# Adding the last expert pass from SBUF with one-hot products on TensorE, with the overflow branch ahead of that pass

**Profile.** The page is one execution under the profiler, slowest core; times in us unless marked ns, Lnnn a source line. Parts: engine busy times, 40 slices in busy tenths (PEclk is TensorE's granted clock), DMA queues, the critical chain, the costliest instruction groups (busy, mean ns, idle before and its releaser), DMA issues.

```text
span 1373.5 us, 32115 instructions
## 1 busy us (share of the span) xinstructions
PE 1241.5 (90%) x13648; PEld 948.9 (69%) x13648; DVE 646.0 (47%) x1458; ACT 393.7 (29%) x828; POOL 471.6 (34%) x396
## 2 busy tenths in 40 slices
PE   7988899989999999999999999987989999898850
PEld 6878689879978987987997897876874333333310
DVE  2848854245246235525624625456665422212128
ACT  2234134225223423422522342232202112211113
POOL 1615682263236237325423624724210121111100
PEclk9999999999999999999999999996689999999985
DMA  8896636934843873693485275269076999999967
GB/s 261 277 245 191 207 110 217 285 102 159 275 154 109 249 246 109 205 289 110 156 272 160 94 253 166 68 200 76 20 315 253 398 418 416 416 416 416 390 226 316
DMA packets 218007, 317.28 MB, mean 231 GB/s; under 512 B 15476, under 2 KB 188224, under 8 KB 209272
## 3 DMA queue, kind: packets, MB, share of 16 engines
q1 hardware_dynamic: 205256, 277.42, 60.2%
q10 hardware_dynamic: 6272, 20.88, 4.7%
q0 software_dynamic: 6336, 16.92, 3.2%
HBM read 294.93 MB, written 26.48 MB: 234 GB/s over the span
## 4 chain that ended last, share of the span: by engine, by line
PE 75%; DVE 8%; DMA 7%; issue 4%; SPq 2%; ACT 2%; POOL 0%; POOLq 0%; DVEq 0%; ACTq 0%
PE psum L1929 20%; PE psum L1925 9%; PE psum L2707 8%; PE psum L2257 7%; PE psum L2118 4%; PE psum L2730 4%; DMA arena<-in_exp_w 4%; PE psum L1869 3%; DMA y_d<-arena 2%; PE psum L1887 2%; PE psum L2044 2%; PE psum L2046 1%; DVE arena L1494 1%; PE psum L2164 1%; DMA arena<-y_d 1%
## 5 line engine op out<-in xcount | busy, mean ns | idle before, releaser
L1929 PE MATMUL psum<-arena 128*128 128x256 f32 (+3 forms) x1536 | 310.7, 356 | 3.3 <-issue 3.3
L1929 PEld LDWEIGHTS psum<-arena 128*128 128x128 f32 x1536 | 254.5, 194 | 32.6 <-issue 4.0
L2707 PE MATMUL psum<-arena 128*64 128x512 f32 (+1 forms) x800 | 164.9, 630 | 14.4 <-DMA arena<-in_exp_w 13.7
L1925 PE MATMUL psum<-arena 128*128 128x128 f32 x1152 | 140.1, 282 | 3.6 <-DVE arena L1327 3.6
L1925 PEld LDWEIGHTS psum<-arena 128*128 128x128 f32 x1152 | 135.8, 197 | 6.4 <-issue 5.8
L1494 DVE COPY_PREDICATED arena<-arena,psum 128x128 f32<-128x128 int32 x280 | 85.3, 305 | 111.7 <-PE psum L2118 104.7
L2707 PEld LDWEIGHTS psum<-arena 128*64 128x64 f32 (+1 forms) x800 | 50.7, 137 | 111.8 <-issue 108.8
L880 POOL TENSOR_TENSOR arena<-arena 128x768 f32<-128x768 f32 (+1 forms) x32 | 59.1, 1848 | 194.8 <-ACT arena L1120 194.8
L2257 PE MATMUL psum<-arena 128*128 128x256 f32 x512 | 116.5, 386 | 1.1 <-ACT arena L1203 1.1
L2257 PEld LDWEIGHTS psum<-arena 128*128 128x128 f32 x512 | 97.9, 194 | 14.7 <-ACT arena L1203 1.5
L2508 POOL DMA_INDIRECT y_d<-arena x22 | 22.0, 1002 | 209.3 <-DVE arena L2631 209.0
(11 more groups left out here) (427 smaller groups left out, 2027.4 us busy)
## 6 DMA issues: line engine op xcount, KB each, us to landing
arena<-in_w_in SPq DMA_DIRECT2D x96, 1024.0 KB, 6.0
arena<-in_exp_w SPq DMA_DIRECT2D x96, 1024.0 KB, 18.2
arena<-in_w_out SPq DMA_DIRECT2D x32, 1024.0 KB, 5.7
arena<-in_w_in SPq DMA_DIRECT2D x24, 512.0 KB, 5.2
arena<-y_d SPq DMA_DIRECT2D x16, 512.0 KB, 11.7
arena<-in_x_prompt ACTq DMA_DIRECT2D x15, 512.0 KB, 6.1
arena<-in_w_in SPq DMA_DIRECT2D x8, 576.0 KB, 4.3
arena<-in_w_in SPq DMA_DIRECT2D x8, 560.0 KB, 4.1
```

Of the source, the lines that this page charges most:

```text
L1925: ins = mm(b[:, j * P:(j + 1) * P], w[:, c, j * P:(j + 1) * P], hT[:, c, :], start=(c == 0), stop=(c == KC - 1))
L1929: ins = mm(b[:, 0:n], hT[:, c, :], w[:, c, 0:n], start=(c == 0), stop=(c == KC - 1))
L2707: ins = mm(bank[2 + q % 2][at:at + width, :].rearrange("p (m n) -> p m n", m=2), xT[q][:, c, at:at + width], w13[n % NB][:, :, c, :], star ...
```

**Old kernel.**

| | before |
|---|---|
| median of 3 runs | 1374.29 us (1371.38 to 1377.69) |
| the profiled execution's own time | 1375.35 us |
| its span in the profile | 1373.5 us |
| busy in the span: PE / DVE / ACT / POOL | 90% / 47% / 29% / 34% |
| chain that ended last: PE / DVE / DMA | 75% / 8% / 7% |
| loop over the experts, first `mm1` to last `mm2` | about 1037 to 1326 us |
| first sum of the last stage | 1334.07 us |

**Reference program.**

```python
x = x + mixers(rms_norm(x, norm1_g)) @ w_out
h2 = rms_norm(x, norm2_g)
# 4 groups of 8 experts: the best group, then the best 2 experts in it, with gates
for e in range(32):
    h = silu(h2 @ w1[e]) * (h2 @ w3[e])       # 1024 -> 256
    y += gate[:, e, None] * (h @ w2[e])       # 256 -> 1024
out = rms_norm(x + y, final_norm_g)
```

**Modification.** Pass 21, the last, no longer scatters its outputs. They stay in the buffer `Y[1]`, and TensorE adds them: for each tile of rows it puts `x2` (times the identity) and then hot x `Y[1]` into PSUM, where hot holds the gate of the slot at the row that the slot belongs to. VectorE's first sum reads PSUM in the place of `x2`. The nine hot matrices are made in passes 9 to 17 from a gathered column of gates, for which the gates are stored to DRAM during the loop. At the start of the loop zeros are scattered to the rows of `y2_d` that pass 21 would have written. The overflow branch of every engine stands between pass 20 and pass 21, and TensorE does `mm2(20)` ahead of `mm1(21)`. The reload takes tiles 0 to 3 first, then the tile of 8 rows, then 4 to 7, the last four after `mm1(21)`.

```diff
 # GpSimd
-        pool.wait_ge(lasting["rows_stored"], 32)
+        outputs_stored(pool)
+        pool.wait_ge(trunk_step("once_pe"), late["positions_made"])
+        nc.gpsimd.memset(Y[1], 0.0).then_inc(trunk_step("pool_const"), 1)
...
-        for q in range(NQ):
+        for q in range(NQ - 1):
             if q + AHEAD < NQ:
                 gather(q + AHEAD)
+            if not q:
+                hold(pool)
+                pool.indirect_dma_start(y2_d, bass.IndirectOffsetOnAxis(ap=last_idx, axis=0), Y[1], None,
+                                        bounds_check=2 * N_ROWS - 1, oob_is_err=False).then_inc(step("y_out1"), 16)
             if q:
                 scatter(q - 1)
-        scatter(NQ - 1)
+        scatter(NQ - 2)
...
+        overflow_pool(pool)
 # in gather(q), GpSimd
+            if q == G_QUAD:
+                reach(pool, "gates_out", 48)
+                reach(pool, "hot", 1)
+                hold(pool)
+                pool.indirect_dma_start(gate_s, None, gate_d, bass.IndirectOffsetOnAxis(ap=last_idx, axis=0),
+                                        bounds_check=2 * N_ROWS - 1, oob_is_err=False).then_inc(step("xg_in1"), 16)
 # ScalarE
+            if q == SOON + 3:
+                reach(act, "gates", 1)
+                for n, at in ((NT - 1, 0), (1, NT - 1), (1, NT)):
...
+                    act.dma_start(gate_d[first:first + 2 * n * count, :].rearrange("(t p k) o -> p t (k o)", t=n, k=2),
+                                  gate_v[0:count, at:at + n, :], allow_slow_non_contiguous=True).then_inc(step("gates_out"), 16)
 # VectorE
+            if 0 <= q - G_QUAD < NTT:
...
+                v.scalar_tensor_tensor(hot[n][:, 0:w], iota[:, 0:w], place_f[:, n:n + 1], gate_s.to_broadcast([P, w]),
+                                       ALU.is_equal, ALU.mult).then_inc(step("hot"), 1)
         def out_rows(q):
-            if q >= NX:
-                reach(dve, f"y_out{q % NX}", 16 * (q // NX))
+            if q:
+                reach(dve, f"y_out{q % NX}", y_free(q))
 # TensorE
-        for q in range(SOON, NQ):
+        for q in range(SOON, NQ - 1):
             mm1(q)
             mm2(q - 1)
             turn_h(q)
             if q + 2 < NQ:
                 transposes(q + 2)
+        mm2(NQ - 2)
+        overflow_pe(pe)
+        mm1(NQ - 1)
+        turn_h(NQ - 1)
+        residual(0)
         mm2(NQ - 1)
+        residual(1)
+        for n, t in enumerate(sequence):
+            if n >= 2:
+                if n >= 4:
+                    reach(pe, "f_half", n - 3)
+                residual(n)
+            elif not n:
+                reach(pe, "hot", 1 + NTT)
+                reach(pe, "y_a", NQ)
+                reach(pe, "y_b", NQ)
+            R = slice(0, NS if t == NT else P)
+            for b in range(2):
+                ins = mm(sums_at[n % 4][R, 512 * b:512 * b + 512], hot[t][:, R], Y[1][:, 512 * b:512 * b + 512],
+                         start=False, stop=True, skip_group_check=True)
+            ins.then_inc(step("t_mm"), 1)
 # residual(n): ident x x2 into the same bank, start=True, stop=False, 2 x 512 columns
 # VectorE, last stage
+            reach(dve, "t_mm", n + 1)
-            v.scalar_tensor_tensor(half[R, :], y2[t][R, 0:D], gate[...], x2[t][R, :],
+            v.scalar_tensor_tensor(half[R, :], y2[t][R, 0:D], gate[...], sums_at[n % 4][R, :],
```

More of the change, by code:

```diff
@@ L336, in slot_sizes @@
 def slot_sizes():
-    return [D] * (3 * NX) + [1] * (2 * NX) + [2 * NTT, TILES, TILES]
+    return [D] * (3 * NX) + [1] * (2 * NX) + [2 * NTT, TILES, TILES, 1]
 def slot_memory(arena, at):
@@ L345, in slot_memory @@
     idx = [ap.bitcast(I32) for ap in parts[3 * NX:5 * NX]]
-    gate, table, tokens = parts[5 * NX:]
+    gate, table, tokens, last_idx = parts[5 * NX:]
     return (parts[0:NX], parts[NX:2 * NX], parts[2 * NX:3 * NX], [idx[0:2], idx[2:4]], gate,
-            table.bitcast(I32), tokens.bitcast(I32))
+            table.bitcast(I32), tokens.bitcast(I32), last_idx.bitcast(I32))
 def preloaded(e):
@@ L370, in build @@
         y2_d = nc.dram_tensor("y2_d", (2 * N_ROWS, D), F32, kind="Internal").ap()
+        gate_d = nc.dram_tensor("gate_d", (2 * N_ROWS, 1), F32, kind="Internal").ap()
         so_d = nc.dram_tensor("so_d", (NS, D), F32, kind="Internal").ap()
@@ L394, in build @@
                                    x2_d, h2_d, lg, rows_d, so_d, w13, w2, lasting, slots)
-                experts(nc, block, step, late, A, O, bank, const, masks_f, x2_d, h2_d, lg, y2_d, kept, w13, w2, lasting, slots)
+                experts(nc, block, step, late, A, O, bank, psum, const, masks_f, x2_d, h2_d, lg, y2_d, gate_d, kept, w13, w2, lasting, slots)
 def trunk(nc, ctx, block, A, O, arena_cols, take, psum, bank, const, masks, x2_d, h2_d, lg, rows_d, so_d, w13, w2, lasting, slots):
@@ L524, in trunk @@
     last_junk = x
-    X, xT_flat, Y, idx, gate, table, tokens = slots
+    X, xT_flat, Y, idx, gate, table, tokens, last_idx = slots
     l_oh, l_S, l_tmp, l_tile_hot, l_slot_hot, l_scratch, l_pos, l_uw, l_uw_i, l_parts_i, l_parts, l_columns, l_addr_i, l_place_i, l_place, l_late = pieces(
@@ L559, in trunk @@
     once = {name: (group, names.index(name)) for group, names in ONCE.items() for name in names}
-    sems, late_part = {}, {}
+    sems, late_part = {}, {"positions_made": once["l_pos_mm"][1] + 1}
     def step(name):
@@ L1756, in late_table @@
             whole_table(slice(SOON, TILES))
+            cp(last_idx, table[:, NQ - 1:NQ])
         def put_oT_s():
@@ L2368, in expert_signals @@
             ("DMA", "s_tail", 16 * 2, "o_weights"),
+            ("DVE", "la hk", NTT, "gates hot"),
+            ("PE", "vn_mm o2_mm", NT, "x2_mm t_mm"),
+            ("DMA", "preloaded preloaded_b", 96, "r_soon gates_out"),
             ("POOL DMA", "xg_in0 y_out0", 16 * ((NQ + NX - 1) // NX), "o_x o_stored")):
@@ L2371, in expert_signals @@
             signals[now] = (was, value)
-    rows_in = [f"y2_in{t}_{k}" for t in range(NTT) for k in range(2)]
-    for b in range(NB):
+    rows_in = [f"y2_in{t}_{k}" for t in [NT] + list(range(NT)) for k in range(2)]
+    last_two = [(N_EXP - 2) % NB, (N_EXP - 1) % NB]
+    for b in [b for b in range(NB) if b not in last_two]:
         for name, per in ((f"w13_in{b}", 32), (f"w2_in{b}", 16)):
@@ L2376, in expert_signals, with experts @@
             signals[rows_in.pop(0)] = (was, value + per * 4)
+    for b in last_two:
+        was, value = signals[f"w13_in{b}"]
+        signals[rows_in.pop()] = (was, value + 32 * 4)
     for name, value in (("w_in3", 16 * 42), ("xin", 16 * NT), ("x2_stored", 16 * (NT - 1 + H_DN)),
-                        ("states_stored", 16 * (1 + 10 + CT))):
+                        ("states_stored", 16 * (1 + 10 + CT)), ("rows_stored", 32), ("preloaded_b", 96 + 48)):
         signals[rows_in.pop(0)] = (name, value)
-    assert not rows_in
+    assert not rows_in and NQ % 2 == 0
     return signals
-def experts(nc, block, trunk_step, late, A, O, bank, const, masks_f, x2_d, h2_d, lg_flat, y2_d, kept, w13, w2, lasting, slots):
+def experts(nc, block, trunk_step, late, A, O, bank, psum, const, masks_f, x2_d, h2_d, lg_flat, y2_d, gate_d, kept, w13, w2, lasting, slots):
     ident = const[:, C_ID:C_ID + P]
@@ L2427, in experts @@
     fg = flat[6][:, 0:D]
+    hot = [const[:, at:at + P] for at in (C_LV + 6 * P, C_LV + 7 * P, C_SUF, C_ONES, C_NST, C_M32 + P, C_M64, C_RANK + P)]
+    hot.append(const[:, C_LEAD:C_LEAD + NS])
+    place_f, gate_s = const[:, C_LEAD + NS:C_LEAD + NS + NTT], const[:, C_LEAD + 24:C_LEAD + 25]
+    G_QUAD = 9
+    sums_at = [psum[:, D * n:D * n + D] for n in (0, 2, 1, 3)]
+    sequence = list(range(4)) + [NT] + list(range(4, NT))
     def load_ranked(sp, n):
@@ L2443, in load_13, with load_2 @@
             sp.dma_start(w13_half(w13[buf], m), src[bass.ds(e, 1)]).then_inc(sem, 16)
-    def load_2(sp, e, buf, sem):
+    spare_2 = w13[0][:, 0].rearrange("p c n -> p (c n)").rearrange("p (c n) -> p c n", c=2)
+    def load_2(sp, e, buf, sem, to=None):
         w2v = A["exp_w2"][0].rearrange("e (c p) n -> e p c n", c=2)
-        sp.dma_start(w2[buf], w2v[bass.ds(e, 1)]).then_inc(sem, 16)
+        sp.dma_start(w2[buf] if to is None else to, w2v[bass.ds(e, 1)]).then_inc(sem, 16)
     def w13_in(b):
@@ L2457, in loads, with further, overflow_sp, body @@
         return n // NB + (1 if n % NB >= AT_ONCE else 0)
+    def further(eng, body):
+        reach(eng, "ov_table", 1)
+        count = eng.value_load(ov_exp_i[0:1, OV:OV + 1], min_val=0, max_val=OVER)
+        with eng.If(count > 0):
+            with eng.Fori(0, count) as i:
+                body(i)
+    def overflow_sp(sp):
+        def body(i):
+            reach(sp, "mm2", NQ - 1)
+            reach(sp, "o_mm2", i + 1)
+            hold(sp)
+            e = sp.value_load(ov_exp_i[0:1, bass.ds(i, 1)], min_val=0, max_val=N_EXP - 1)
+            load_13(sp, e, 1, step("o_weights"))
+            load_2(sp, e, 0, step("o_weights"), spare_2)
+        further(sp, body)
```

(181 more changed lines are left out.)

**After the run.** The kernel now needs 0.62% more time.

The changed kernel is slower: 1384.56 us (1377.66 to 1386.7) against 1372.68 us (1368.09 to 1377.69) for the kernel before, ratio 1.0062, 95% interval 1.0040 to 1.0083. By this ratio the loss is 8.5 us; the two medians lie 11.9 us apart and the two profiled spans 9.7 us (1373.5 and 1383.2 us), so its size is known to a few microseconds. The profiled execution of the changed kernel took 1385.04 us.

What follows compares the result with a forecast made beforehand. The prediction took transfers to bound the loop over the experts and VectorE the end. To 1374.3 us it added 1 us for the later end and 2 us for zeros and gates: 1377 us, between 1369 and 1385.

Steps and rivals of the forecast that it cites:

- The gates, priced as bytes at 1 us: In the loop over the experts: storing and gathering gates in tiny pieces costs an estimated 1 us.
- the middle case: Whole kernel: 1377 us, no difference beyond 0.5%, chance 0.68 for the same.
- its strongest way to a slower end: In the loop: zeros and gates hold TensorE up, weight loads start late, about 1384 us; chance of slower 0.22.
- The extra zeros and gates in the loop, 2 us: In the loop: scattered zeros (0.5 MB, about 1.3 us) and gates (1 us) together add about 2 us.
- The end, 1 us later than before: Last stage: VectorE's adding starts near 1335, a microsecond later, and its rest is as long as before.
- the 7 us of the prediction: Last pass: its second product moves back by 3.6 us, 0.9 for transpose and copy, 1 for branch, 1.5 for clock.
- a halved clock: Last pass on TensorE: idle time halves the clock for the transposes behind it, adding 1.5 us.
- The branch, priced at 1 us: Ahead of the last pass: TensorE now passes the branch, which delays the last second product by about 1 us.
- 5.3 us from the start of the last second product to the first sum: Kernel's end: second product (3.65 us), evacuation (0.7 us) and first one-hot product (about 0.9 us) precede VectorE's adding.
- A one-hot product of a tile: Kernel's end on TensorE: the first one, ahead of VectorE's adding, takes about 0.9 us.
- The reload of the outputs, 7 us earlier and off the path: Kernel's end: without the last scatter the reload starts some 7 us earlier; VectorE waits for TensorE's last pass instead.

**Why the prediction held in its range and missed its middle.**

The prediction was 1377 us, between 1369 and 1385, and no difference beyond 0.5%. Measured were 1384.56 us, 0.44 us inside the upper end, with four of the ten runs above it: that the range held is in part luck.

The main cause is the wait for the stored gates on GpSimd, ahead of the gather of the rows of pass 9. The changed kernel takes 1.0062 of the time before (8.5 us of 1372.68); with the gate gather moved from pass 9 to pass 11, and all else of the change kept but the passes in which the hot matrices are made, it takes 1.0003. That the wait suffices to slow the loop was shown too: the store and the wait put into the old kernel, with nothing else of the change, gave 1.0036. And with the gates stored in 136 pieces instead of 1032, and all else of the change kept, the time was 1.0005 of that before; there the hot matrices are made in the same passes as in the changed kernel. The two kernels at 1.0003 and 1.0005 are called mended below.

- **The gates, priced as bytes at 1 us: this step failed.** The prediction counted their storing and gathering as transfer time in a loop limited by transfers. As bytes they are nothing: 8 KB. But they are 1032 pieces of 8 bytes, GpSimd waited 21.2 us for them, GpSimd issues its gathers in order, and so the rows of pass 9 were gathered 25 us later than before, some 22 us of it by this wait. TensorE had work for some 14 us of the 25 and stood still for 10.8. ScalarE had issued the stores 1.4 us before GpSimd came to the wait, and a scatter of the kernel before has a median of 8.4 us from issue to landing: the price was that of landing. With the same bytes in 136 pieces the gates were gathered 9 us after the stores began, not 22, and the kernel 1.0005 of the time before. The Trainium skill, in "DMA: Bandwidth & Descriptors", section "Queues, rings and completion order", says that a DMA engine takes turns between its queues a packet at a time; by that rule every small packet waits for a packet of weights. The trace agrees in so far as 1072 packets took 22 us and 160 took 9, while the engines were at a share of 1.02. The 1072 packets themselves took 0.6 us of each engine's time, an estimate from their share in the old kernel with the same stores, 1.2% of 50 us.
- **That a loop limited by transfers takes up a delay of TensorE was the silent assumption behind the middle case, and it failed.** Here it holds only while loads are queued. A load waits for a buffer that TensorE has read, so 10.8 us without TensorE used up the queue: no load was issued for some 20 us, and transfers fell from 417 to 365 GB/s for 80 us, which is 10 us of transfers. TensorE's waits for weights took up only 3.8 us (13.7 before, 9.9 after). The prediction named this very chain as its strongest way to a slower end, behind the gates or the zeros, and gave slower only 0.22. The gates did it; the zeros cost 1.0 us of TensorE's time. Its 1384 us for that case was not added up from terms, so that 1384.56 were measured is luck.
- **The extra zeros and gates in the loop, 2 us: a little high once the wait is out of the way.** In the mended kernels the loop from its first product to the first product of pass 20 took 263.13 us (gates gathered later) and 263.08 us (stored in 136 pieces), against 261.90 before: 1.2 us more. Some 1.0 us of delay shows as a wait and not as bytes: TensorE's transposes early in the loop stood 1.8 to 1.9 us behind the scatter of zeros and the index copy that waits for it, where they stood 0.9 us before.
- **The end, 1 us later than before: near in sum, wrong in its terms, and so by luck.** Measured from the first product of pass 20, the last second product began at 23.07 us before and at 27.04 us after, or 28.31 and 28.33 us in the two mended kernels, so it moved back by 4.0 to 5.3 us and not by the 7 us of the prediction, 1.5 us of which were for a halved clock. The 4.0 us are 1.9 us for the first tile's product with `x2`, which TensorE does ahead of it and the prediction left out, and 2.2 us more of idle time (0.75 and 2.78 us, where there were 1.36 us). The branch, priced at 1 us, shows no idle time on TensorE. In the changed kernel the clock was not halved; in the mended ones the product ahead of it took 1.3 us more. Behind it the prediction was too short: 5.3 us from the start of the last second product to the first sum, where 7.4 to 7.8 us were measured. A one-hot product of a tile, which the prediction took at 0.9 us, takes 1.8 us, and the product that adds `x2` for the second tile (1.98 us) stands in front of it. The two errors cancel: the first sum began 34.65 us after that point before, 34.46 us in the changed kernel and 36.10 and 36.11 us in the mended ones.
- **The reload of the outputs, 7 us earlier and off the path: right.** It was issued 7.1 us earlier, and VectorE's first sum waited for TensorE's one-hot product instead. This is where the gain that the change could have had went: the last pass's hidden values, which had been formed under the second product of the pass before, are formed with TensorE idle (2.78 us), and two products of 1.9 us follow the last second product. VectorE's 39 us behind the first sum did not change.

Not tried: the old order of products with the outputs kept in SBUF, which would tell what the new order costs by itself.

**What to carry to other kernels.**

A tiny transfer is to be priced by when it lands and by who stands in line behind the wait for it, not by its bytes: here 8 KB cost 8 us or more because an in-order queue of gathers waited behind 1032 pieces. Here a loop limited by transfers took up only a part of a delay, as its loads hung on the delayed engine; with buffers that are freed by that engine, count how long the loads in flight last. And where work is moved to an engine to take a wait off another, write down what the moved work now waits for: the new first sum was ready no earlier than the old.

**What was not expected of the hardware.**

1032 pieces of 8 bytes, 8 KB in all, took about 21 us to land while the DMA engines were full (share 1.02), in the changed kernel and in the old one with the same stores (GpSimd's waits were 21.22 and 21.08 us); 136 pieces took 9 us. The 1072 packets of the 1032 pieces took 1.2% of the engines' time in 50 us, an estimated 0.6 us of each engine, so that nearly all of the 21 us was waiting. The same idle time of 2.78 us on TensorE ahead of the last pass's second transposes was followed by different clocks: in the changed kernel the granted clock stayed at 1.00 of 2.4 GHz, and the first tile's product with `x2` took 1.88 us; in the two mended kernels it was 0.58 and 0.57 on average over that product, most of it at 1.2 GHz, and the product took 3.16 and 3.17 us. The runs do not show why.
